# Attention layers of a streaming encoder: engine orders from a schedule in time instead of ticks

## The diff under test

`tick_plan` goes. A function `schedule` at build time lists each operation of the attention layers with its engine, a duration, what it needs, a rank, and the PSUM bank it takes or frees; then it runs them in time, at each step the operation that can start first, the better rank ahead. The result is one list for each engine, and each engine's program is that list in order. `weight_plan` takes its slots from the same schedule.

Besides the order:

- the projections q, g, out and gate are two operations of four matmuls each (in the last phase, out is seven and one), so that other work can stand in between;
- the casts of `out` go from VectorE to ScalarE;
- a normalisation reads its factor straight from the PSUM bank, which stays taken until the eighth has ended; ScalarE's copy goes;
- squares of a norm wait for one slice of H each, no longer for all eight; the final norm of group 0 comes ahead of the norm of phase 7;
- in the last phase the embedding's sums, and in the last norm the sums of squares, are VectorE's instead of GpSimd's, and two buffers (SIG, SIGE) are used in turn; after the last scan the five score banks serve projections too;
- GpSimd sets the ones ahead of a head's scans with one memset for each head instead of four.

```diff
-Z_AHEAD = 3
-KEEP_AHEAD = 1
-VALUES_AT = 9
-GATE_AT = 11
-HEAD_END = GATE_AT - 3
+O_BANK = 5
+PROJ_BANKS = 2
...
+def parts_of(k, b):
+    if k == "out" and b == 7:
+        return (range(0, 7), range(7, 8))
+    return (range(0, 4), range(4, 8))
...
+def schedule(units):
...
+    for x in units:
+        u, b, hd, ii = x["u"], x["b"], x["hd"], x["ii"]
+        op(("S", u), "PE", 0.25 * wide(x), ("remain", u - Z_RING) if u >= Z_RING else None,
+           ("qcopy", b, hd) if x["first"] and ii == 0 else None, rank=-2000.0)
+        op(("keep", u), "ACT", 0.15 + 0.44 * wide(x), ("S", u), rank=-50.0)
+        op(("remain", u), "DVE", scan(x), ("keep", u), ("share", u - 4) if u >= 4 else None, rank=0.8)
...
+            for k, dur in (("q", 1.0), ("g", 1.0)):
...
+                op((k, b, hd, 0), "PE", dur, ready, ("load", "QG", b, hd), free, rank=rank, bank="take", since=by(rank))
+                op((k, b, hd, 1), "PE", dur, (k, b, hd, 0), rank=rank - 500.0, lag=FAR, bank=(k, b, hd, 0))
...
+            op(("bh", b, d), "DVE", 0.7, ("out", b, d, 1), rank=0.7, frees=("out", b, d, 0))
+            op(("cast", b, d), "ACT", 0.65, ("bh", b, d), rank=0.4)
...
+    while len(end) < len(ops):
...
+                t = max(r, clock[e])
+                if v["bank"] == "take":
+                    if not banks:
+                        continue
+                    t = max(t, min(banks.values()))
...
+                score = v["rank"] if e == "PE" else r + v["rank"]
+                if pick is None or t < pick[0] - 1e-9 or (t <= pick[0] + 1e-9 and score < pick[1]):
+                    pick = (t, score, k)
...
+        if k == ("remain", n_u - 1):
+            banks.update({z: end[k] + HOP for z in range(Z_RING)})
...
+    return order, bank_of, slot_of, before
...
+        def heads_in(k, b, hd, part):
+            pb = bank_of[k, b, hd]
+            if part == 0:
+                take(pb)
...
+            for kk in parts_of(k, b)[part]:
...
+        def norm_spread(n):
+            pb = bank_of["bc", n]
+            take(pb)
+            spread(n, pb)
+            free[pb] = at("hn_made", n, 7)
...
+        for x in order["PE"]:
...
+        def cast(b, d):
+            act.wait_ge(*at("bh_out", b, d))
+            act.copy(out=HTB[:, b % 2, d, :], in_=H3[:, d, group(b) * 512:(group(b) + 1) * 512]) \
+                .then_inc(*done("bcast_made", b, d))
...
         def normalise(n, k):
-            dve.wait_ge(*at("rsb_made", n))
+            rs = RSB
+            if n > NB0:
+                dve.wait_ge(*at("bc_acc", n))
+                rs = PS[bank_of["bc", n]][:, :]
...
-            for x in tk["pieces"]:
-                if x[0] == "cast":
-                    b, d = x[1], x[2]
-                    dve.wait_ge(*at("bh_out", b, d))
-                    dve.tensor_copy(out=HTB[:, b % 2, d, :], in_=H3[:, d, group(b) * 512:(group(b) + 1) * 512]) \
-                        .then_inc(*done("bcast_made", b, d))
...
+        def add_square(n, k):
+            dve.wait_ge(*at("sq_made", n, k))
+            if k > 1:
+                dve.wait_ge(*added(n, k - 1))
+            dve.tensor_tensor(out=SQ, in0=SQ, in1=SQT, op=ALU.add).then_inc(*done("last_added", n, k))
...
-            pool.memset(P3[:, x["ii"], x["c0"]:x["c0"] + 1], 1.0).then_inc(*done("one_made", u))
+            pool.memset(BP[:, 0:4 * 513:513 + 128], 1.0).then_inc(*done("one_made", b, hd))
```

More of the change, by code:

```diff
@@ L379, in weight_plan @@
+def weight_plan(order, slot_of, before, widx):
     plan = []
-    who = [None] * NS
-    def put(key, u, s, tick, use):
-        plan.append(dict(key=key, unit=u, slot=s, before=who[s], tick=tick, use=use))
-        who[s] = key
     for p in A_PHASES:
@@ L513, in program @@
     units = attention_units()
-    ticks = tick_plan(units)
+    order, bank_of, slot_b, before_b = schedule(units)
     n_u = len(units)
-    items = [x for tk in ticks for x in tk["pieces"] if x[0] in PE_PIECES]
-    bank_of = {x: 6 + i % 2 for i, x in enumerate(items)}
     last_unit = [x["u"] for x in units if x["last"] and x["ii"] == 3]
-    wplan = weight_plan(ticks, widx)
+    wplan = weight_plan(order, slot_b, before_b, widx)
+    load_of = {w["key"]: w for w in wplan}
     slot_of = {w["key"]: w["slot"] for w in wplan}
@@ L525, in at_sem, with ple_made, added, sig_of @@
         return f"at{m // 2 % AT_RING}_{m % 2}"
+    def ple_made(b, d):
+        return at("last_ple" if b == 7 else "bh_ple", b, d)
+    def added(n, k):
+        return at("last_added" if n == NF0 + 3 else "sq_added", n, k)
+    def sig_of(b, d):
+        return SIG if b == 7 and d % 2 == 1 else SIGE
     def cols(n):
@@ L818, in scalar_program @@
+        def norm_spread(n):
+            pb = bank_of["bc", n]
+            take(pb)
+            spread(n, pb)
+            free[pb] = at("hn_made", n, 7)
+        does = {"S": scores, "V": values, "out": mix_out, "gate": embed_gate, "pin": embed_values, "ms": norm_sums,
+                "bc": norm_spread}
+        for x in order["PE"]:
+            if x[0] in ("q", "g"):
+                heads_in(*x)
+            else:
+                does[x[0]](*x[1:])
     def scalar_program():
@@ L942, in vector_program @@
+        def cast(b, d):
+            act.wait_ge(*at("bh_out", b, d))
+            act.copy(out=HTB[:, b % 2, d, :], in_=H3[:, d, group(b) * 512:(group(b) + 1) * 512]) \
+                .then_inc(*done("bcast_made", b, d))
+        does = {"keep": keep, "qcopy": queries, "gsig": gate_sigmoid, "esig": embed_sigmoid, "cast": cast, "sq": square}
+        for x in order["ACT"]:
+            does[x[0]](*x[1:])
     def vector_program():
@@ L1169, in released @@
+        for x in order["DVE"]:
+            does[x[0]](*x[1:])
     def released(key):
@@ L1383, in load, with load_unit, store_normed @@
                 .then_inc(*done(f"bring{w['slot']}", w["key"], by=16))
-        todo = [w for w in wplan if w["key"][1] != "a"]
-        sp.wait_ge(*at("wb", n_wb - 1))
-        for i, tk in enumerate(ticks):
-            u = tk["u"]
-            while todo and todo[0]["tick"] <= i:
-                load(todo.pop(0))
-            if u is not None and 0 <= u < n_u and u % 2 == 1:
-                turn(u // 2)
-            for x in (ticks[i - 1]["pieces"] if i >= 1 else []):
-                if x[0] == "hn" and x[1] >= NF0:
-                    store(x[1] - NF0, x[2])
+        def load_unit(*key):
+            load(load_of[key])
+        def store_normed(n, k):
+            store(n - NF0, k)
+        does = {"turn": turn, "load": load_unit, "store": store_normed}
+        sp.wait_ge(*at("wb", n_wb - 1))
+        for x in order["SP"]:
+            does[x[0]](*x[1:])
         sp.wait_ge(*at("y", 3, 7))
```

686 lines of the change are left out of this document (336 added, 350 removed).

## The computation

```python
def stick_breaking(q, k, v):
    scale = 1.0 / np.sqrt(B_HEAD_DIM)
    for i in range(S // Q_BLOCK):
        z = jnp.einsum('bthd,bshd->bhts', qb, kb).astype(jnp.float32) * scale
        causal = s_pos[None, :] < t_pos[:, None]
        log_beta = jnp.where(causal, jax.nn.log_sigmoid(z), -jnp.inf)
        log_1m = jnp.where(causal, jax.nn.log_sigmoid(-z), 0.0)
        suffix = lax.cumsum(log_1m, axis=3, reverse=True) - log_1m
        a = jnp.exp(log_beta + suffix).astype(vb.dtype)
        outs.append(jnp.einsum('bhts,bshd->bthd', a, vb))

def reference(...):
    ...
            qg = hn @ b_w_in[j]
            q, gate = jnp.split(qg, 2, axis=-1)
            o = stick_breaking(q, k_sh, v_sh).reshape(B, S, B_WIDTH)
            mix = (o * jax.nn.silu(gate)) @ b_w_out[j]
        h = h + mix
        h = h + jax.nn.sigmoid(h @ ple_gate_w[i]) * (p[i] @ ple_w[i])
    return rmsnorm(h, final_g)
```

## Where the time went without the edit

| | |
|---|---|
| median of 3 runs | 2502.13 us (2498.01 to 2503.53) |
| the profiled execution | 2499.0 us |
| its span on the slowest core (core 7) | 2498.0 us; the other cores 2485.1 to 2497.4 us |
| busy, share of the span: TensorE, VectorE, ScalarE, GpSimd | 84%, 65%, 32%, 42% |
| start of the attention phases, last head product, end | 1309.5, 2418.6, 2498.0 us |

### Its profile

How to read it: one execution, slowest core, us unless ns; L and a number is a source line. 1 busy time by engine, 2 the same in 40 slices (tenths; PEclk the granted TensorE clock), 3 DMA queues, 4 the chain that set the end, 5 groups by cost and what they waited for, 6 DMA issues and landing times.

```text
span 2498.0 us, 36509 instructions; the slowest of 8 cores (2485.1 to 2498.0 us)
## 1 busy us (share of the span) xinstructions
PE 2095.2 (84%) x9460; PEld 920.3 (37%) x9460; DVE 1627.2 (65%) x2236; ACT 810.5 (32%) x1530; POOL 1056.1 (42%) x1392
## 2 busy tenths in 40 slices
PE   0799999999999999999996768787877768787863
PEld 0344444444444444444442223333323223333331
DVE  0368455764477456754328898878568988878553
ACT  1233023421333023311324444434233443434321
POOL 2132002311032003201327777767456877767453
PEclk9999999999999999999997789889889979888987
DMA  7157544764467445754434666756455756857553
GB/s 187 35 97 124 82 71 83 118 112 70 87 102 117 77 78 93 116 100 76 70 76 93 127 120 126 158 122 159 109 134 114 153 114 131 156 122 157 141 137 94
DMA packets 362358, 277.00 MB, mean 111 GB/s; under 512 B 306480, under 2 KB 308784, under 8 KB 361520
## 3 DMA queue, kind: packets, MB, share of 16 engines
q1 hardware_dynamic: 331840, 162.78, 29.4%
q0 software_dynamic: 30320, 111.88, 27.0%
HBM read 304.67 MB, written 29.36 MB: 134 GB/s over the span
## 4 chain that ended last, share of the span: by engine, by line
PE 62%; DVE 13%; issue 8%; POOL 7%; ACT 5%; DMA 3%; SPq 1%; DVEq 0%; POOLq 0%; ACTq 0%
PE ps L605 9%; PE ps L658 9%; PE ps L635 8%; PE ps L641 8%; PE ps L766 7%; PE ps L671 4%; PE ps L776 4%; POOL SQQ L1228 3%; DVE BP L1105 3%; PE ps L786 3%; ACT ps L906 2%; PE ps L727 2%; DVE BP L1109 2%; PE ps L745 2%; DVE BP L1102 2%
## 5 line engine op out<-in xcount | busy, mean ns | idle before, releaser
L1310 POOL TENSOR_TENSOR HTO<-BP 128x512 bf16<-128x512 f32 (+1 forms) x480 | 443.4, 930 | 309.0 <-DVE BP L1102 194.7
L1201 POOL DMA_DIRECT2D RING<-wts x176 | 95.9, 546 | 778.7 <-PE ps L658 212.5
L906 ACT ACTIVATE ps<-ps 128x512 f32<-128x512 f32 (+3 forms) x640 | 309.1, 518 | 168.5 <-PE ps L727 167.5
L727 PE MATMUL ps<-XK,MISC 128*128 128x512 bf16 (+3 forms) x640 | 227.3, 377 | 156.5 <-DVE BP L1105 61.0
L1105 DVE TENSOR_TENSOR_SCAN BP<-ps,BP,CST 128x512 f32<-128x512 f32 x256 | 313.0, 1263 | 15.3 <-ACT ps L906 9.5
L1228 POOL TENSOR_TENSOR SQQ<-SQQ 128x512 f32<-128x512 f32 x168 | 220.3, 1311 | 195.9 <-ACT SQQ L838 195.4
L766 PE MATMUL ps<-HTA,RING 128*128 128x512 bf16 x1024 | 278.6, 425 | 12.3 <-DVE HTA L965 5.4
L658 PE MATMUL ps<-XK,RING 128*128 128x512 bf16 x1024 | 229.6, 387 | 11.6 <-DVE XK L1043 11.6
L1102 DVE TENSOR_TENSOR_SCAN BP<-ps,CST 128x512 f32<-128x512 f32 (+3 forms) x256 | 199.2, 807 | 33.9 <-ACT ps L906 30.8
L745 PE MATMUL ps<-AT_ALL,GV 128*128 128x512 bf16 (+3 forms) x640 | 191.4, 385 | 33.9 <-DVE HTO L1122 13.3
L838 ACT ACTIVATE SQQ<-H 128x512 f32<-128x512 f32 x192 | 120.2, 630 | 204.5 <-POOL SQQ L1228 185.9
(11 more groups left out here) (89 smaller groups left out, 3138.1 us busy)
## 6 DMA issues: line engine op xcount, KB each, us to landing
RING<-wts POOLq DMA_DIRECT2D x144, 512.0 KB, 5.6
RING<-wb SPq DMA_DIRECT2D x96, 512.0 KB, 4.0
wb<-wts POOLq DMA_DIRECT2D x40, 512.0 KB, 8.4
RING<-wb SPq DMA_DIRECT2D x64, 320.0 KB, 3.4
RING<-wts POOLq DMA_DIRECT2D x32, 320.0 KB, 4.2
H<-x SPq DMA_DIRECT2D x32, 256.0 KB, 12.2
y<-H SPq DMA_DIRECT2D x32, 256.0 KB, 4.3
AT_ALL<-HTO SPq DMA_TRANSPOSE x288, 3.1
```

The costliest lines, as they stand in the source:

```text
L727: pe.matmul(PS[z][:, x["c0"]:], lhsT=QT[x["hd"] % 2][:, x["ii"] * 128:(x["ii"] + 1) * 128], rhs=KT3[:, x["hd"], x["j"] * 512 + x["c0"]:(x[ ...
L906: act.activation(out=z, in_=z, func=AF.Sigmoid, scale=-float(SCALE)).then_inc(*done("sn_made", u))
L1310: pool.tensor_tensor(out=AA[u % (2 * AA_PAIRS)][:, c0:], in0=before, in1=left, op=ALU.subtract).then_inc(*done("a_made", u))
```

## Measured

New time over old: 0.9506, so faster.

The changed kernel takes **2377.39 us** (median of 4 runs, 2376.45 to 2377.74), the kernel before 2500.91 us in the same comparison (4 runs, 2498.01 to 2503.53). The ratio is 0.9506, 95% interval 0.9489 to 0.9522: faster by 123.5 us. In some executions of a kernel the cores of one die show a lower granted clock and the time is some per cent longer; the ratios leave these out, the medians of the experiments do not. The profiled execution took 2376.45 us; its longest core, 2, has a span of 2375.4 us, the others 2364.8 to 2373 us.

A forecast was written before the change was run, and what follows sets the result against it. VectorE was busiest in long phases, TensorE in short ones, neither full. Phases 95.7 us less (66.3 long, 29.4 short) plus tail 30.2 made 125.9 off 2499.0, giving 2373.1; 3.1 added for the median: 2376 us, range 2325 to 2455.

The forecast's parts named there:

- What leaves VectorE: Attention phases: casts to ScalarE at about 0.63 us each, normalisations at 0.69; long phases' VectorE work 596.3 to 576.0 us.
- What the order takes out of the idle time: VectorE's waits at projections and L1102, 71% of its idle time: seven tenths go; long phases 66.3 us less with VectorE's savings.
- The halves only halve a wait: Projections split four and four: given, with the order moving the rest, as ground for taking seven tenths of those waits.
- a sign of being wrong: Idle time moving to scans or scores, short-phase clock below 0.85, normalisations of 0.9, or values' wait well above 17.3 us.
- The short phases: Four phases with one or two key blocks, TensorE busiest: a third of its idle time goes, 29.4 us.
- TensorE's own queue with its two banks: Short phases: the chain taken to limit them, a gate projection keeping its bank through a sigmoid and a product.
- The tail: After the last head product: 79.4 us falls to 49.2, 30.2 less, with squares and sums inside the gates' time.
- The clock: Rival, short phases: TensorE's granted clock falls to 0.77 of full speed, 56 us more, 2432 us; chance 0.12.
- The slower rival: Scores ahead of the halves: their 156.5 us wait for scans doubles and holds up projections, 2532 us; chance 0.08.
- Engines meet a plan whose durations are not theirs: Mechanism of the rival that the order brings nothing: in-order engines get new waits replacing the old; 2452 us, chance 0.12.
- the order brings nothing of its own: Rival: only VectorE's 20.3 us in long phases and the tail's 30.2 remain, 2452 us; chance 0.12, 0.02 of it no change.
- The plan did not hold almost fully: Judges the rival that the plan holds almost fully: busiest engine at 97% of each phase, 2300 us; chance 0.08.

The follow-up runs named there:

- after: The changed kernel itself, as against the kernel before: 2377.39 us, ratio 0.9506.
- the kernel with the order alone: Changed kernel with projections whole, casts on VectorE, ScalarE's copy of the norm's factor back and last phase as it was: 2421.69 us, ratio 0.9681.

## Afterwards

### Why the prediction came out as it did

**The total** was forecast at 2376 and measured at 2377.4 us. That it is 1 us off is luck, as it holds errors of opposite sign: the long phases came 17.0 us shorter than forecast, the short ones 19.7 longer. Some of both is work that crossed the cuts, so the two are best judged through the ledger of waits and the experiments.

**What leaves VectorE** was right in kind and size. Casts cost 0.618 us on ScalarE (0.63 forecast) under its idle time. The normalisation costs 0.732 us, not 0.69, but clearly below 0.903; undoing it costs 7.5 us. The traces show where that comes from. The 28 normalisations with no GpSimd instruction beside them took 0.741 us in after, the 15 such ones in the kernel before 0.744. Beside GpSimd's work they took 0.730 in after, at most 0.743, but 0.934 before, up to 2.77. With ScalarE's copy back, so with both inputs in SBUF, the two are 0.743 and 0.967 us again. So an input in PSUM is not faster; it avoids the waiting that the prediction suspected in the 0.903. The Trainium skill's rule (Perfetto Trace Analysis, Optimizing Scalar/DVE Operations), about 125 ns of access to PSUM against 60 to SBUF, is not what this place shows: 0.741 against 0.744 with GpSimd idle.

The sum counted this work in the long phases only, 20.3 us. There VectorE's work fell by 26.6 us (596.3 to 569.7), over the whole body by 45.6.

**What the order takes out of the idle time** is the step that failed, in its reasons above all. "The halves only halve a wait" was the ground for seven tenths of the waits at projections and at L1102. The runs show: halves about 1 us; the order cut the projection waits by two thirds with halves (121.6 to 39.5 us) and without (43.7 us: 4.1, 17.3 and 22.3 at the embedding's product); and L1102's wait, which should have fallen with them, rose to 73.2.

Of the 152.4 us 39.7 went over the body, 26% and not 70%. In the long phases, for which the sum uses the share, 60.1 us became 28.2 and VectorE's whole idle time 35.3 where 46.0 was forecast: better than forecast, and not by halves. In the short ones 92.4 us became 84.5, as the first scans took back most of what the projections' waits had given up. Idle time that moves to the scans was named as a sign of being wrong, and so was a longer wait for values, which came with 18.8 us more.

**The short phases** missed by most. The prediction named the right chain, "TensorE's own queue with its two banks", and still took a third of TensorE's idle time, 29.4 us. TensorE's idle time fell by 6.4 us (88.1 to 81.7). The query and gate projections waited 7.0 us in these phases before (L766) and 28.4 after (L839): with the rest in a faster order, the two banks were waited for more. With a third bank TensorE's idle time falls to 41.3 us (349.3 less 308.0 busy), and with some work gone over the cuts the phases take 349.3 us, 71.5 below before. The two banks were the limit: a chain that was read correctly was not carried into the number.

**The tail** was right in sum, 49.8 us against 49.2, by errors that cancel. These rows of TensorE's timeline after, and one of VectorE's, show its steps: output projections, a gate, the last gate's pin, the sum over partitions, and the normalisations.

```profile
2326.65 5.77 PE L854 MATMUL ps<-HTO,RING 128*128 128x512 bf16 x18 [0.47 <-DVE HTO L1215]
...
2339.27 1.89 PE L868 MATMUL ps<-HTA,RING 128*128 128x512 bf16 x8 [2.32 <-ACT HTA L1024]
...
2341.42 1.89 PE L868 MATMUL ps<-HTA,RING 128*128 128x512 bf16 x7
...
2356.10 0.59 PE L881 MATMUL ps<-WP,RING 128*128 128x512 bf16 x2
2361.06 1.60 PE L646 MATMUL ps<-CSTF,SQQ 128*128 128x1 f32 x8 [4.36 <-DVE SQQ L1246]
```
```profile
2367.17 5.36 DVE L1060 SCALAR_TENSOR_TENSOR H<-H,VEC,ps 128x512 f32<-128x512 f32 x8 [2.30 <-PE ps L654]
```

Gates come 2.15 us apart, not 2.47: eight took 17.4 us instead of 19.8 (2339.27 to 2356.69). The first output projections began 1.1 us after the last head product, and 35 of their matmuls ran to 2336.95, 10.3 us instead of 8.9; add and cast took 2.3 us instead of 1.5. Squares and sums fit inside the gates.

**The rivals.** The clock did not fall: in the short phases it rose from 0.90, 0.89, 0.89, 0.91 to 0.95, 0.97, 0.93, 0.99, toward the upper of its two levels, and in b0 from 0.77 to 0.80. The slower rival, scores that wait for scans and hold up projections, did not come: that wait fell from 156.5 to 102.8 us. "Engines meet a plan whose durations are not theirs" is a real mechanism, though: with durations 1.7 times too long the kernel is 139 us slower than after. That it did not decide here fits figures near the chip's: 0.25 us for a matmul where the row of the tail has 0.247. That the order brings nothing of its own is excluded by the kernel with the order alone, 80 us faster than before. The plan did not hold almost fully either: the 2300 us of that case were not reached, even with a third bank.
